# Adaptive-norm modulation sums moved between stages of a three-layer network

**Profiler page.** How to read it: one execution, slowest core, us unless ns; L and a number is a source line. 1 busy time by engine, 2 the same in 40 slices (tenths; PEclk the granted TensorE clock), 3 DMA queues, 4 the chain that set the end, 5 groups by cost and what they waited for, 6 DMA issues and landing times. The chain is left out here.

```text
span 4641.5 us, 66658 instructions
## 1 busy us (share of the span) xinstructions
PE 4171.2 (90%) x25838; PEld 3310.6 (71%) x25838; DVE 2388.3 (51%) x4600; ACT 1560.5 (34%) x2088; POOL 1450.9 (31%) x601
## 2 busy tenths in 40 slices
PE   5999996869999999999999959799978988997988
PEld 3777774748888888788888824388857865776866
DVE  6776765867886888433333365456533213433211
ACT  2445443213334444322222210144324412433421
POOL 2323322324443333344444400011124431323432
PEclk9999997989999999999999979899989999998999
DMA  3222326833334555555555516300013321211321
GB/s 149 100 96 85 106 75 233 298 102 129 129 127 154 181 181 181 178 192 184 188 186 191 166 58 192 96 3 3 3 37 95 95 105 48 66 54 64 99 98 55
DMA packets 272559, 555.17 MB, mean 120 GB/s; under 512 B 16712, under 2 KB 150472, under 8 KB 267376
## 3 DMA queue, kind: packets, MB, share of 16 engines
q1 hardware_dynamic: 272368, 552.55, 35.5%
HBM read 472.71 MB, written 79.77 MB: 119 GB/s over the span
## 5 line engine op out<-in xcount | busy, mean ns | idle before, releaser
L1678 POOL TENSOR_TENSOR peer_wl<-peer_wf,peer_wh 128x1024 fp32r<-128x1024 f32 x272 | 706.3, 2597 | 986.8 <-ACT peer_wh L1691 986.8
L1765 PE MATMUL peer_y<-peer_xh,peer_wh 128*128 128x512 f32 x1152 | 455.9, 396 | 29.8 <-DVE peer_xl L1837 29.8
L1691 ACT ACTIVATE peer_wh<-peer_wf 128x1024 fp32r<-128x1024 f32 x272 | 286.4, 1053 | 547.5 <-PE peer_y L1767 518.3
L1767 PE MATMUL peer_y<-peer_xh,peer_wl 128*128 128x512 f32 x1152 | 449.4, 390 | 0.0
L1766 PE MATMUL peer_y<-peer_xl,peer_wh 128*128 128x512 f32 x1152 | 449.4, 390 | 0.0
L1796 PE MATMUL peer_y<-peer_twh,peer_wh 128*128 128x512 f32 x1024 | 405.3, 396 | 11.0 <-DVE peer_twl L1905 11.0
L1797 PE MATMUL peer_y<-peer_twl,peer_wh 128*128 128x512 f32 x1024 | 405.1, 396 | 0.0
L1798 PE MATMUL peer_y<-peer_twh,peer_wl 128*128 128x512 f32 x1024 | 404.9, 395 | 0.0
L659 POOL TENSOR_TENSOR br_wl<-br_wf,br_wh 128x1024 fp32r<-128x1024 f32 x80 | 197.2, 2465 | 420.7 <-ACT br_wh L861 420.7
L1962 POOL TENSOR_TENSOR up_wl<-up_wf,up_wh 128x1024 fp32r<-128x1024 f32 x88 | 211.2, 2400 | 342.6 <-ACT up_wh L1991 342.6
L1977 PE MATMUL up_acc<-up_xh,up_wh 128*128 128x512 f32 x704 | 275.8, 392 | 47.0 <-DVE up_xl L2027 47.0
(11 more groups left out here) (516 smaller groups left out, 8961.1 us busy)
## 6 DMA issues: line engine op xcount, KB each, us to landing
peer_wf<-in_u SPq DMA_DIRECT2D x128, 512.0 KB, 3.3
peer_wf<-in_v SPq DMA_DIRECT2D x128, 512.0 KB, 3.5
up_wf<-in_w_gu SPq DMA_DIRECT2D x88, 512.0 KB, 3.5
br_wf<-in_w_in SPq DMA_DIRECT2D x80, 512.0 KB, 3.2
mix_aw<-in_w_ada SPq DMA_DIRECT2D x40, 1024.0 KB, 7.2
acts<-peer_aout SPq DMA_DIRECT2D x128, 256.0 KB, 2.0
gates<-peer_gout SPq DMA_DIRECT2D x16, 2048.0 KB, 7.3
peer_gout<-gates SPq DMA_DIRECT2D x32, 1024.0 KB, 7.7
```

The lines of the kernel that those rows point to most:

```text
L1678: nc.gpsimd.tensor_tensor(wl[:, t % SLOTS], wf[:, t % 2], wh[:, t % SLOTS], ALU.subtract).then_inc(w_low, 1)
L1691: nc.scalar.activation(wh[:, t % SLOTS], wf[:, t % 2], ACT.Copy).then_inc(w_high, 1)
L1765: nc.tensor.matmul(out, wh[:, slot, k], xh[:, k], start=(k == 0), stop=False)
L1767: last = nc.tensor.matmul(out, wl[:, slot, k], xh[:, k], start=False, stop=(k == KT - 1))
```

**Timings so far.**

| | before |
|---|---|
| median of 3 runs | 4645.68 us (4644.84 to 4654.81) |
| the profiled execution, its own time | 4643.22 us |
| its span | 4641.5 us |
| TensorE (PE) busy | 4171.2 us, 90% |
| VectorE (DVE) busy | 2388.3 us, 51% |
| ScalarE (ACT) busy | 1560.5 us, 34% |
| GpSimd (POOL) busy | 1450.9 us, 31% |
| mean granted TensorE clock | 0.949 |
| moved by DMA | 555.17 MB, mean 120 GB/s |
| up-weight tile, 512 KB, issue to landing | 3.5 us |
| modulation half chunk in the mixing phase, 1024 KB, issue to landing | 7.2 us |
| matmuls of the mixing phase | 721.7 to about 984 us |
| matmuls of the RWKV projection | 2764.7 to about 2985 us |
| value loop of the expert phase | about 1962 to 2681 us |
| first up phase, matmuls | from 3493 us to about 3730 us |

**Task.**

```python
# first block (layer 0 of the kernel)
mod = jax.nn.silu(c) @ w_ada[l] + b_ada[l]
shift1, scale1, gate1, shift2, scale2, gate2 = jnp.split(mod[:, None, :], 6, axis=-1)
...
x = layer_norm(ALPHA * x + gate1 * mixed, ln1_g[l], ln1_b[l])
h2 = x * (1.0 + scale2) + shift2
y_ffn = peer_ffn(h2, peer_w_query[l], peer_sub_keys[l], peer_u[l], peer_v[l])
x = layer_norm(ALPHA * x + gate2 * y_ffn, ln2_g[l], ln2_b[l])

# second block (layers 1 and 2 of the kernel)
for i in range(DEPTH_2):
    mod = c_act @ ada_w[i] + ada_b[i]
    sh1, sc1, g1, sh2, sc2, g2 = [t[:, None, :] for t in jnp.split(mod, 6, axis=-1)]
    h = _rms(x) * (1.0 + sc1) + sh1
    ...                                   # y: RWKV mixer (i = 0) or mLSTM mixer (i = 1)
    x = x + g1 * y
    h = _rms(x) * (1.0 + sc2) + sh2
    x = x + g2 * _swiglu(h, ffn_w_gu[i], ffn_w_down[i])
return _rms(x) * final_w
```

**Patch.** The mixing phase keeps the 16 halves of layer 0, over 20 tiles. Layer 1's sums become steps in the expert phase, one step of 128x512 per expert for 96 experts from the ninth on; their data are pieces of four steps (1 MB) that go into two halves of `H`, and the 48 column matmuls stand at the phase's end. Layer 2's sums go from the RWKV projection to the first up phase: 24 pieces over 18 pairs of tiles, two halves of `H` again. Both up phases now list their rounds one by one in place of a hardware loop (on SyncE, TensorE and DVE), and the projection's loads become a loop.

```diff
--- before.py
+++ after.py
@@ -266,6 +266,33 @@
     for n in range(HALF // P):
         last = nc.tensor.matmul(out[:, n:n + 1], part[:, n * P:(n + 1) * P], C.ones[:, 0:1], start=True, stop=True)
     return last
+PIECES = 24
+def ada_piece(io, layer, n):
+    c, h = divmod(n, 2)
+    return io["w_ada"][12 * layer + c][:, 4 * h:4 * h + 4]
+def ada_step(nc, acc, out, w, csil, k):
+    if k == 0:
+        return nc.vector.tensor_scalar(acc, w, csil[:, 0:1], None, ALU.mult)
+    return nc.vector.scalar_tensor_tensor(out=out if k == KT - 1 else acc, in0=w, scalar=csil[:, k:k + 1], in1=acc,
+                                          op0=ALU.mult, op1=ALU.add)
+def add_bias(nc, C, link, layer, sums):
+    at = 48 * layer
+    link(nc.vector.tensor_tensor(C.mod[:, at:at + 48], sums, C.v("b_ada", at, 48), ALU.add))
+    for part_n in (1, 4):
+        col = at + 8 * part_n
+        link(nc.vector.tensor_scalar(C.mod[:, col:col + 8], C.mod[:, col:col + 8], 1.0, None, ALU.add))
 def ada_phase(nc, io, C):
@@ -1183,7 +1210,7 @@
 MIX_TILES = [("a", i, 0) for i in range(KT)] + [("s", i, h) for i in range(KT) for h in range(2)] + [
     ("y", i, 0) for i in range(KT)]
-MIX_ADA = 40
+MIX_ADA = 16
 def mix_phase(nc, io, C):
@@ -1204,8 +1231,7 @@
     T = len(W)
     BANKS, SLOTS, STAGE, RING = 5, 2, 4, 3
     SOURCES = KT + SSD_TILES
-    LAST_ADA = 28
-    OF_LAYER0 = 16
+    LAST_ADA = 20
     def halves_of(t):
...
@@ -1294,7 +1316,7 @@
             def _(pe):
                 def columns(h):
                     pe.wait_ge(weighted, h + 1)
-                    ada_columns(nc, columns_of(h), part[:, h % 2], C).then_inc(summed, 1)
+                    ada_columns(nc, mods[:, 2 * h:2 * h + 2], part[:, h % 2], C).then_inc(summed, 1)
                 for t, (kind, i, half) in enumerate(W):
                     r = number(kind, i)
@@ -1370,18 +1392,12 @@
                     dve.wait_ge(ada_loaded[h % RING], 16 * (h // RING + 1))
                     if h >= 2:
                         dve.wait_ge(summed, h - 1)
-                    csil = C.csil[:, 0:8] if h < OF_LAYER0 else C.csil[:, 8:16]
-                    ada_half_sums(nc, link, asum[:, h % 2], part[:, h % 2], aw[:, h % RING], csil, weighted)
-                def finish(layer):
-                    dve.wait_ge(summed, MIX_ADA if layer else OF_LAYER0)
-                    at, end = (48, 96) if layer else (16, 48)
-                    link(nc.vector.tensor_tensor(C.mod[:, at:end], mods[:, layer, 0:end - at], C.v("b_ada", at, end - at),
-                                                 ALU.add))
-                    for part_n in (1, 4):
-                        col = 48 * layer + 8 * part_n
-                        if layer or part_n == 4:
-                            link(nc.vector.tensor_scalar(C.mod[:, col:col + 8], C.mod[:, col:col + 8], 1.0, None, ALU.add))
+                    ada_half_sums(nc, link, asum[:, h % 2], part[:, h % 2], aw[:, h % RING], C.csil[:, 0:8], weighted)
+                def finish():
+                    dve.wait_ge(summed, MIX_ADA)
+                    link(nc.vector.tensor_tensor(C.mod[:, 16:48], mods[:], C.v("b_ada", 16, 32), ALU.add))
+                    link(nc.vector.tensor_scalar(C.mod[:, 32:40], C.mod[:, 32:40], 1.0, None, ALU.add))
                 def take(t):
                     kind, i, half = W[t]
@@ -1420,12 +1436,11 @@
                     if t == T - KT:
                         take(t - 1)
                         mixed_low(KT - 1)
-                        finish(0)
+                        finish()
                     for h in halves_of(t):
                         sums(h)
                     if t >= 1 and t != T - KT:
                         take(t - 1)
-                finish(1)
 def split_residual_phase(nc, C, name, weights, kt, layer, part, alpha, src=None, halves=None):
@@ -1577,7 +1592,10 @@
                  "wt_high", "wt_low")
         (x_high, x_low, w_high, w_low, projected, evicted, scored, score_kept, selected, exp_in, exp_out, turned,
          sel_kept, rows_ready, crossed, gates_kept, weighted, wt_high, wt_low) = (ph.sem(n) for n in names)
+        piece_loaded = [ph.sem(f"piece_loaded{r}") for r in range(2)]
+        stepped, columns_s, x_done = (ph.sem(n) for n in ("stepped", "columns", "x_done"))
         chain_s = ph.sem("chain")
+        parts = ph.sb("parts", [P, 8, ADA_CHUNK])
         xh, xl = ph.sb("xh", [P, KT, S], F32R), ph.sb("xl", [P, KT, S], F32R)
         wf = ph.sb("wf", [P, 2, KT, P])
         wh, wl = ph.sb("wh", [P, SLOTS, KT, P], F32R), ph.sb("wl", [P, SLOTS, KT, P], F32R)
@@ -1607,6 +1625,18 @@
         wts = words[:, 6144:6144 + 2 * S].rearrange("p (r n) -> p r n", n=S)
         twh, twl = ph.sb("twh", [P, 2, S], F32R), ph.sb("twl", [P, 2, S], F32R)
         banks = ph.ps("y", [P, KT, S])
+        tables = (first, second)
+        def part_of(c):
+            if c < 8:
+                return parts[:, c]
+            c, h = divmod(c - 8, 2)
+            return tables[c][:, 4 * h:4 * h + 4].rearrange("p a n -> p (a n)")
+        def step_at(e):
+            n = e - 8
+            return n if 0 <= n < 12 * KT else None
         acc = banks[:, 0:2]
         sc = banks[:, 2:4].rearrange("p j (b n) -> p j b n", n=P)
         cross = banks[:, 4:6].rearrange("p j (b n) -> p j b n", n=P)
@@ -1670,6 +1700,12 @@
                         load_weights(e + A_RING - 1)
                     if e + SLOTS < P:
                         load(SCORE_TILES + e + SLOTS)
+                    if e % 4 == 1 and (e - 5) // 4 in range(PIECES):
+                        n = (e - 5) // 4
+                        if n >= 2:
+                            sp.wait_ge(stepped, 4 * (n - 1))
+                        sp.dma_start(C.H[:, 4 * (n % 2):4 * (n % 2) + 4], ada_piece(io, 1, n)
+                                     ).then_inc(piece_loaded[n % 2], 16)
             @block.gpsimd
             def _(pool):
@@ -1829,6 +1865,13 @@
                         add_values(SLOTS * i + m, m)
                 for m in range(SLOTS):
                     add_values(P - SLOTS + m, m, end=(m == SLOTS - 1))
+                pe.wait_ge(stepped, 12 * KT)
+                pe.wait_ge(x_done, 1)
+                for c in range(12):
+                    for n in range(4):
+                        last = nc.tensor.matmul(banks[:, 0, 4 * c + n:4 * c + n + 1], part_of(c)[:, n * P:(n + 1) * P],
+                                                C.ones[:, 0:1], start=True, stop=True)
+                last.then_inc(columns_s, 1)
             @block.vector
             def _(dve):
@@ -1904,14 +1947,26 @@
                     dve.wait_ge(wt_high, e + 1)
                     nc.vector.tensor_tensor(twl[:, e % 2], wts[:, e % 2], twh[:, e % 2], ALU.subtract
                                             ).then_inc(wt_low, 1)
+                    if step_at(e) is not None:
+                        c, k = divmod(step_at(e), KT)
+                        n = 2 * c + k // 4
+                        if k % 4 == 0:
+                            dve.wait_ge(piece_loaded[n % 2], 16 * (n // 2 + 1))
+                        if k:
+                            dve.wait_ge(stepped, KT * c + k)
+                        ada_step(nc, part_of(c), part_of(c), C.H[:, 4 * (n % 2) + k % 4], C.csil[:, 8:16], k
+                                 ).then_inc(stepped, 1)
                 dve.wait_ge(projected, TILES)
                 dve.wait_ge(wt_low, P)
                 link.restart()
                 for k in range(KT):
                     r = k % 2
                     link(nc.vector.tensor_scalar(wts[:, r], banks[:, k], C.m(0, 5, k), None, ALU.mult))
+                    dve.sem_inc(x_done, 1)
                     nc.vector.scalar_tensor_tensor(out=C.X[:, k], in0=C.X[:, k], scalar=ALPHA, in1=wts[:, r],
                                                    op0=ALU.mult, op1=ALU.add)
+                dve.wait_ge(columns_s, 1)
+                add_bias(nc, C, link, 1, banks[:, 0, 0:48])
     norm_phase(nc, C, "ln2", C.X, C.X, 1, KT, D, EPS_LN, weight=lambda t: C.v("ln2_g", t),
                bias=lambda t: C.v("ln2_b", t), center=True)
@@ -1941,14 +1996,40 @@
             xh, xl = ph.sb("xh", [P, KT, S], F32R), ph.sb("xl", [P, KT, S], F32R)
             wf = ph.sb("wf", [P, SLOTS, KT, P])
             wh, wl = ph.sb("wh", [P, SLOTS, KT, P], F32R), ph.sb("wl", [P, SLOTS, KT, P], F32R)
+            piece_loaded = [ph.sem(f"piece_loaded{r}") for r in range(2)]
+            stepped, columns_s, chain_s = (ph.sem(n) for n in ("stepped", "columns", "chain"))
+            part = ph.sb("part", [P, 2, ADA_CHUNK])
+            asum, mods = ph.ps("asum", [P, 2, ADA_CHUNK]), ph.ps("mods", [P, 48])
             act_sb, prod = ph.sb("act", [P, 2, S]), ph.sb("prod", [P, 2, S])
             acc = ph.ps("acc", [P, BANKS, S])
             ROUNDS = FF_TILES // 2
+            def pieces(at):
+                n = PIECES * (at - 2) // 18
+                end = PIECES * (at - 1) // 18
```

(102 more changed lines are left out.)

**After the run.** Run time went up by 2.3%.

The changed kernel takes 4759.26 us (median of 4 runs, 4757.56 to 4759.78) against 4650.25 us for the kernel before in the same session (4644.84 to 4654.82). The ratio is 1.0231, with a 95% interval of 1.0216 to 1.0246: 109 us slower. The profiled execution took 4758.77 us and its span is 4757.0 us.

The account below looks back on a forecast made before the run. The prediction had a different bound in each of four stages: DVE-delayed TensorE in mixing, full TensorE in the expert loop, the load queue's loop in the up stage. -50 - 28 + 3 + 85, about 10 us slower: 4656 us, range 4605 to 4695.

Parts of the forecast that it names:

- Mixing stage: Mixing stage: TensorE often waits; keeping 16 of 40 half sums removes about 94 us of DVE work, so it loses 50 us.
- RWKV projection: RWKV projection: loses 13.5 us of column matmuls and vector sums behind 13.8 us of idle time, about 28 us together.
- Expert stage: Expert value loop: TensorE full and DVE a third busy, so the steps hide; columns at its end cost some 3 us.
- First up stage: First up phase: TensorE is full, but the weight-load queue now waits in line for DVE; adds about 85 us.
- a loop through the load queue: First up phase: queue, ScalarE and DVE wait in turn; about 15 us a pair, 18 with two pieces, against 10.9.
- the columns' 7 us: First up phase: 7 us of column matmuls, taken as hidden in the about 85 us added over 18 pairs.
- The direction: Whole kernel: about 10 us slower; chances 0.53 slower, 0.20 within 0.2%, 0.27 faster by over 0.2%.
- The rival: First up phase, from the experiments, not the prediction: DVE work, GpSimd contention or extra loads cost the time; no chance given.

**Why the prediction was right in direction and wrong in size.**

**The main cause.** The changed kernel is 109 us slower because in the first up phase TensorE and the load queue wait, in the order of their own lists, for modulation steps (the scaled row sums of the third layer, moved there by the change) that DVE takes only after the pair of weight tiles just finished. That stage went from 261.3 to 453.6 us. With both waits put one pair of tiles later, and the same steps, bytes and column matmuls (the small matmuls by a column of ones that add DVE's sums over the partitions), the stage took 282.8 us and the kernel 4589.1 us in place of 4759.26: these two places in the lists cost 170 us of kernel time.

**Mixing stage: the mechanism held, the size was 15 us short.** I forecast 50 us from 24 fewer half sums on DVE, without saying how the 50 divide. The matmuls went from 262.5 to 197.5 us, 65.0 us less. Of these, 39.2 us are idle time of TensorE (46.2 to 7.0), nearly all of it ahead of the column matmuls (43.6 to 5.4), and 25.8 us are busy time (216.3 to 190.5). The 96 fewer column instructions account for 15.8 us of the busy time (24.6 to 8.8), and the other 10 fit the granted clock, 0.90 over the stretch before and 0.96 after. I had named the wait and the clock and not the column matmuls; no run separates these parts.

**RWKV projection: right.** Forecast 28 us from the column matmuls and the vector sums that leave it, measured 28.7 (261.8 to 233.1). The small products no longer wait for vector sums (13.8 us of idle time became 0.4), and 96 column matmuls are gone from the stage.

**Expert stage: the loop right, its end mis-sized.** The 96 steps hid in the value loop: up to its last matmul the stretch grew by 2.3 us. The end was forecast at 3 us for the columns and cost 11.7. DVE finishes its residual, which runs beside them, and then waits 8.0 us for the columns. The 96 column instructions kept TensorE busy for 19.5 us, 0.20 us each, at a granted clock of 0.60 over those 20 us; in the RWKV projection of the kernel before 96 of them took 13.5 us, 0.14 us each, at a clock of 0.95, and that is the price that I had used.

**First up stage: one wait seen, the larger one missed.** This is the step that failed. I forecast 85 us from a loop through the load queue: it waits for DVE's steps before it fetches the next weights, the weights are late, ScalarE is late, and with it the next steps. The loop is there: with the columns alone moved one pair later the stage took 373.5 us, 112 more than before the change, so the term was some 27 us too small. (Its own working does not give 85 either: 12 pairs at 15 us and 6 at 18 against 10.9 make 92. The 18 pairs of this kernel took 16.5 us in the mean, which makes 101, so the loop itself was seen nearly right.) But I wrote that the columns' 7 us were hidden in that loop. Their own wait was not priced: TensorE does a chunk's columns before the first tile of the pair that follows, at which time DVE has not begun the chunk's last steps. In the changed kernel that is 12 waits, 132.5 us together. This wait is worth 80.1 us of the stage on top of the loop (453.6 - 373.5), and with the 27 it makes the whole miss of 107. With the loads alone moved one pair later the stage still took 424.2 us, 163 more than before. The two waits end on the same steps and overlap, so 112 and 163 do not add up; the stage grew by 192.3.

**The clock, not in the sum.** During each of the 12 waits, of 9.6 to 13.8 us, TensorE's granted clock fell to 0.50 (1.2 GHz), and it worked at that for about 5 to 8 us afterwards. Of the 192.3 us of the stage, 140.6 are more idle time (19.0 to 159.6) and 51.7 more busy time; the column matmuls account for 22.4 of these, and the rest, 29 us, fits the lower clock (0.96 to 0.80 over the stage).

**The range.** All stages but the first up phase were forecast at -75 us (-50 - 28 + 3) and came to -76.8 (-65.0 - 28.7 + 11.7, and 5.2 in the rest): two errors in them cancelled, which is luck. So the whole miss of some 100 us is the up stage, 85 against 192, and the range of 4605 to 4695 us, which rested on that one loop, could not hold it. The direction has luck in it as well: a forecast of 10 us slower is smaller than the errors of single terms (15 us in the mixing stage, 9 at the end of the expert stage, 107 in the up stage).

**The rival.** That DVE's added work, hid_l waiting beside GpSimd, or the extra loads were the cost is ruled out: with both waits moved hid_l (the low part of the stage's output, a subtraction on DVE) still took 2.47 us and each step 0.75 us, while the stage shrank by 171 us. Nor did the rounds that are now written out in place of a hardware loop cost: the second up phase, written out too but without steps, took 241.2 us from first to last matmul before and after. The Trainium skill, on the page "SBUF — State Buffer", section "Who interferes with whom", says that a DVE instruction with two SBUF inputs contends with a GpSimd instruction that reads SBUF. In the section "SBUF: two separate sides" the same page of the Trainium skill says that whichever of the two starts first has the shared ports for its whole instruction. The traces agree: in the changed kernel a GpSimd subtraction ran from 3494.7 to 3497.1 us, and hid_l, begun at 3495.2, ended at 3497.6; it takes up to 2.48 us where its shortest instance takes 0.69 us. It did not bound this stage.

**What stays open.** The 21.5 us that the stage costs even with both waits moved are 8.2 us of idle time (27.2 against 19.0) and 13.3 us of busy time. The idle time is one wait: the first two pieces stand ahead of the weights of the second pair in the load queue, and TensorE waits 8.2 us for those weights. The column matmuls keep TensorE busy for 11.4 us. No run loaded the first pieces later or took the columns out, so this rests on the trace alone.

**What to carry to other kernels.**

When work is tucked beside another engine's loop, look at where each engine's list consumes the result, not only at whether the producer has room: here DVE had room and TensorE and the load queue asked one pair too early, which turned a gain of 62 us into a loss of 109. Write down for each wait which iteration produces the value and when in that iteration it is produced; if it is the tail of the iteration just ended, give the consumer one more iteration of distance. A load queue that waits for a producer holds up every later load in its list, and two waits on the same producer hide each other: mending one of them gave back 29 or 81 us of the 170.

**What the runs showed of the hardware that was not expected.**

An idle TensorE of about 10 us costs more than the 10 us: in the changed kernel the granted clock was down to 0.50 before each of the 12 waits ended, and TensorE then worked at half speed for about 5 to 8 us. Waits of 7.2 us did it too: in the kernel in which only the piece loads come one pair later, six of the 12 waits are that short, and in the 4.8 us after each of the 12 the clock is 0.50. There the 105.1 us of waits came with 36 us more busy time than in the kernel without them (291.8 against 255.6).

A short DVE step moved its neighbour into GpSimd's time. In the expert value loop the product of gates and activations (both in peer_gout) followed the subtraction that makes the low part (peer_twl) at once and often ran ahead of GpSimd's subtraction; with a 0.75 us step between them it starts just after the subtraction has begun. These are a timeline of DVE in the kernel before, and one of DVE and one of GpSimd in the changed one:

```profile
2099.71 0.69 DVE L1905 TENSOR_TENSOR peer_twl<-peer_gout,peer_twh 128x512 fp32r<-128x512 f32 x1 [4.08 <-ACT peer_twh L1752]
2100.53 0.69 DVE L1896 TENSOR_TENSOR peer_gout<-peer_gout 128x512 f32<-128x512 f32 x1
```

```profile
2101.80 0.75 DVE L285 SCALAR_TENSOR_TENSOR peer_parts<-H,csil,peer_parts 128x512 f32<-128x512 f32 x1
2102.47 2.90 DVE L1939 TENSOR_TENSOR peer_gout<-peer_gout 128x512 f32<-128x512 f32 x1
```

```profile
2102.19 2.63 POOL L1714 TENSOR_TENSOR peer_wl<-peer_wf,peer_wh 128x1024 fp32r<-128x1024 f32 x1 [2.97 <-ACT peer_wh L1727]
```

The product takes 2.90 us in place of 0.69 and ends at 2105.4, some 0.5 us after GpSimd's subtraction does at 2104.8. Its mean in a 400 us stretch of the loop rose from 1119 to 2582 ns. It cost next to nothing here (the value loop's matmuls took 718.3 us against 717.4), since TensorE is full in that loop and DVE was a third busy. In a loop bounded by DVE a 0.75 us step would cost about 2.2 us, an estimate from these numbers (0.75 + 2.58 - 1.12 us).
